# Delta-rule scan of a hybrid block: chunk states by three products, values projected by tokens

**Profile.** How to read it: one execution, slowest core, us unless ns; L and a number is a source line. 1 busy time by engine, 2 the same in 40 slices (tenths; PEclk the granted TensorE clock), 3 DMA queues, 4 the chain that set the end, 5 groups by cost and what they waited for, 6 DMA issues and landing times.

```text
span 481.6 us, 11409 instructions; the slowest of 8 cores (470.2 to 481.6 us)
## 1 busy us (share of the span) xinstructions
PE 417.6 (87%) x4718; PEld 353.6 (73%) x4718; DVE 315.9 (66%) x821; ACT 193.0 (40%) x356; POOL 123.1 (26%) x92
## 2 busy tenths in 40 slices
PE   1889998997996977788979998899868999999992
PEld 0667775675675757677868887788868999999991
DVE  2857688997699688478673434642347767667672
ACT  4846556772235542243234443044024323323232
POOL 2425373433220005012021100000003453544541
PEclk9999999999997996999799999959989999999995
DMA  8973122122021541300020001019973999999211
GB/s 222 320 258 109 45 88 87 44 88 88 22 68 44 162 147 45 90 3 4 3 67 3 5 3 47 1 51 320 299 246 126 301 345 321 306 338 314 96 44 44
DMA packets 19635, 62.78 MB, mean 130 GB/s; under 512 B 2104, under 2 KB 3264, under 8 KB 19584
## 3 DMA queue, kind: packets, MB, share of 16 engines
q1 hardware_dynamic: 19584, 62.06, 39.7%
HBM read 61.52 MB, written 0.52 MB: 129 GB/s over the span
## 4 chain that ended last, share of the span: by engine, by line
PE 58%; DVE 27%; issue 6%; ACT 4%; DMA 2%; POOLq 0%; POOL 0%; SPq 0%; DVEq 0%; ACTq 0%
PE bank L912 16%; PE bank L923 6%; PE bank L491 3%; PE bank L655 3%; PE bank L872 3%; DVE s_MKA L1465 3%; DVE s_outer L1395 2%; PE bank L572 2%; DVE s_Tblk L1399 2%; PE bank L458 2%; PE bank L676 2%; PE bank L598 2%; PE bank L460 2%; DVE s_xsq L1239 2%; PE bank L459 2%
## 5 line engine op out<-in xcount | busy, mean ns | idle before, releaser
L1756 POOL TENSOR_TENSOR s_wlo<-s_draw,s_whi 128x1024 fp32r<-128x1024 f32 x15 | 35.4, 2358 | 126.9 <-ACT s_whi L1215 126.9
L1703 POOL TENSOR_TENSOR s_wlo<-s_raw,s_whi 128x1024 fp32r<-128x1024 f32 x18 | 43.8, 2434 | 59.0 <-ACT s_whi L969 58.9
L458 PE MATMUL bank<-s_xhi,s_whi 128*128 128x512 f32 x136 | 55.5, 408 | 2.9 <-DVE s_xlo L1260 2.2
L912 PE MATMUL bank<-s_xn,s_far 128*128 128x130 f32 x448 | 53.9, 279 | 3.8 <-ACT s_xn L1197 3.8
L912 PEld LDWEIGHTS bank<-s_xn,s_far 128*128 128x128 f32 x448 | 53.4, 193 | 5.0 <-issue 3.9
L460 PE MATMUL bank<-s_xhi,s_wlo 128*128 128x512 f32 x136 | 53.3, 392 | 0.0
L459 PE MATMUL bank<-s_xlo,s_whi 128*128 128x512 f32 x136 | 53.0, 390 | 0.0
L458 PEld LDWEIGHTS bank<-s_xhi,s_whi 128*128 128x128 f32 x136 | 25.6, 188 | 14.1 <-issue 5.5
L491 PEld LDWEIGHTS bank<-s_xraw,s_raw 128*128 128x128 f32 x176 | 26.7, 222 | 8.8 <-issue 7.9
L491 PE MATMUL bank<-s_xraw,s_raw 128*128 128x131 f32 (+2 forms) x176 | 29.8, 332 | 3.4 <-DVE s_vbuf L1280 3.4
L1465 DVE TENSOR_TENSOR s_MKA<-bank,s_cst 64x256 f32<-64x256 f32 x32 | 13.5, 422 | 25.5 <-PE bank L598 24.7
(11 more groups left out here) (282 smaller groups left out, 944.8 us busy)
## 6 DMA issues: line engine op xcount, KB each, us to landing
s_raw<-in_units SPq DMA_DIRECT2D x49, 512.0 KB, 4.8
s_far<-in_units SPq DMA_DIRECT2D x32, 512.0 KB, 7.2
s_draw<-in_units SPq DMA_DIRECT2D x22, 512.0 KB, 5.8
s_xraw<-in_x SPq DMA_DIRECT2D x8, 512.0 KB, 12.8
s_table<-in_table SPq DMA_DIRECT2D x1, 768.0 KB, 4.1
s_x_own<-in_x SPq DMA_DIRECT2D x1, 520.0 KB, 3.8
s_gend<-in_gend SPq DMA_DIRECT2D x1, 512.0 KB, 15.1
out<-s_y SPq DMA_DIRECT2D x2, 256.0 KB, 2.3
```

The lines of the kernel that those rows point to most:

```text
L458: e.matmul(bank[u % 4][:], hi[:, k, :], xhi[h][:, k, :], start=k == 0, stop=False)
L912: m = e.matmul(bank[n % 4][:, 0:OT], w[:, k, :], xn2[:, k, :], start=k == 0, stop=k == KT - 1)
L1703: e.tensor_tensor(wlo[u % SPLITS][:], slot(SPLIT[u])[:], whi[u % SPLITS][:].bitcast(F32), ALU.subtract).then_inc(lo_made, 1)
L1756: e.tensor_tensor(dlo[j % DRAWS][:], draw[j % DRAWS][:], dhi[j % DRAWS][:].bitcast(F32), ALU.subtract).then_inc(dlo_made, 1)
```

**Timings so far.**

- time, median of 3 runs: 484.67 us (482.53 to 514.62)
- profiled execution, its own time: 483.49 us
- its span on the slowest core (others 470.2 to 478.6): 481.6 us
- TensorE busy: 417.6 us (87%)
- VectorE busy: 315.9 us (66%)
- ScalarE busy: 193.0 us (40%)
- GpSimd busy: 123.1 us (26%)
- chain that ended last: TensorE 58%, VectorE 27% of the span
- L655, TensorE, the solving products: 96 instructions from 225 to 345 us, 301 ns each, 13.6 us busy
- L1395, VectorE, products of the inverse: 118, 24.4 us in all
- L1703, GpSimd, low part of the weights, 128x1024: 18, 2434 ns each

**Reference program.**

```python
prev = jnp.pad(p[:, :-1], ((0, 0), (1, 0), (0, 0)))      # the frame before
p = p + (prev - p) * mu                                   # mixed with it
r, k, v, wd, ad, gd = jnp.split(p, RWKV_SPLITS, axis=-1)
...
def step(state, inp):                                     # state (B,H,Dv,Dk)
    r_t, w_t, k_t, v_t, kk_t, a_t = inp
    sa = jnp.einsum('bhvk,bhk->bhv', state, -kk_t)
    state = (state * w_t[:, :, None, :]
             + sa[..., None] * (kk_t * a_t)[:, :, None, :]
             + v_t[..., None] * k_t[:, :, None, :])
    return state, jnp.einsum('bhvk,bhk->bhv', state, r_t)
```

**Change tried.** The scan steps the state chunk by chunk, with three products for each: X (A times the state, added to the values' part), U (the inverse times X), S (B times U, added to the keys' part). MKA, X, U and S are made of 64x64 products that go round the four quadrants of the array (FOUR). K alone is turned by 128x128 transposes, B by products with a unit matrix; A and V are not turned. The decay of A and of the state is applied by GpSimd. The results of X and U are copied in two halves: by ScalarE alone for chunks 0 to 5, by ScalarE and VectorE from chunk 6 on (`shared`). The scores of the attention move from the last tile to tiles 3 to 6. The value blocks are projected with the frames on the partitions, copied by ScalarE, shifted by one frame by DMA within SBUF, and mixed by GpSimd; the order of the inverse's parts on VectorE changes with the new list.

```diff
-        INVERT_AT = {0: {0: 0, 2: 1, 6: 2, 8: 3, 9: 4}, 1: {0: 5, 2: 6, 6: 7, 8: 8, 9: 9}, 2: {0: 10, 2: 11, 6: 12, 8: 13, 9: 14}}
-        SCAN = [("X1", 0)]
...
+        FOUR = [(e_, g, q) for q in range(2) for e_, g in ((0, 0), (1, 1), (0, 1), (1, 0))]
...
+        def shared(n):
+            return n >= 2 * BATCH - 2
...
+        PARTS = 30
+        INVERT_AT = {("MKA", 1): 4, ("S", 0): 4, ("S", 1): 4, ("MKA", 2): 1, ("S", 2): 4, ("S", 3): 4, ("MKA", 3): 1, ("S", 4): 4, ("S", 5): 4}
+        SCAN = []
+        parts_done = 0
         for t in range(TILES):
...
-                parts = [("ROW_A", t + 1), ("EXPAND", t + 1), ("ZTA", t), ("ROW_V", t + 1), ("MN0", t), ("MKA", t + 1), ("ROW_K", t + 1), ("MN1", t)]
-                parts += ([("W", t + 1)] if merge else []) + [("ROW_B", t + 1), ("REC0", t)]
-                parts += [("VALUES", t), ("U", t)] if t == LAST - 1 else []
-                parts += [("X1", t + 1)] + ([("T21", t + 1)] if merge else []) + [("REC1", t)]
+            n = 2 * t
+            if t < LAST:
+                merge = t + 1 >= BATCH
+                steps = [("X", n), ("MKA", t + 1), ("U", n), ("VALUES", n), ("S", n), ("K", t + 1)] + ([("W", t + 1)] if merge else [])
+                steps += [("X", n + 1)] + ([("T21", t + 1), ("SCORES", t + 1 - BATCH)] if merge else [])
+                steps += [("U", n + 1), ("VALUES", n + 1), ("S", n + 1), ("B", t + 1)]
             else:
-                parts = [("SCORES", 0), ("RT", t), ("ZTA", t), ("SCORES", 1), ("MN0", t), ("MR", 0), ("SCORES", 2), ("MN1", t), ("SCORES", 3),
-                         ("MR", 1), ("REC0", t), ("U", t), ("SCORES_HALO", t), ("MR_HALO", t)]
...
-                parts = [x for n, part in enumerate(parts) for x in [part] + ([("INVERT", INVERT_AT[t][n])] if n in INVERT_AT[t] else [])]
-            SCAN += parts
+                steps = [("RT", t), ("X", n), ("MRK", 0), ("U", n), ("VALUES", n), ("S", n), ("MRB", 0), ("X", n + 1), ("MR_HALO", 0), ("Y_STATE", 0),
+                         ("U", n + 1), ("V_OWN", 0), ("SCORES_HALO", 0)]
+            for step in steps:
+                SCAN.append(step)
+                if step in INVERT_AT:
+                    SCAN.append(("INVERT", (parts_done, parts_done + INVERT_AT[step])))
+                    parts_done += INVERT_AT[step]
...
+            def previous_values(h, j):
+                e.wait_ge(value_kept, BATCH * h + j + 1)
+                if h and j == 0:
+                    e.wait_ge(projected, len(SPLIT))
+                    e.wait_ge(value_shifted[3], 32)
+                    e.dma_start(Vprev[1][0][0:1, :], spread[0:1].rearrange("p a b -> p (a b)")).then_inc(value_shifted[0], 16)
+                e.dma_start(Vprev[h][j][1:P, :], Vtok[h][0:P - 1, j, :]).then_inc(value_shifted[j], 16)
+                if j < BATCH - 1:
+                    e.dma_start(Vprev[h][j + 1][0:1, :], Vtok[h][P - 1:P, j, :]).then_inc(value_shifted[j], 16)
+                elif h == 0:
+                    e.wait_ge(pool_sem, 1)
+                    e.dma_start(spread[0:1].rearrange("p a b -> p (a b)"), Vtok[h][P - 1:P, j, :]).then_inc(value_shifted[j], 16)
...
+            def value_unit(u, between={}):
+                h, i = u // len(MAIN), u % len(MAIN) - MIXED
+                e.wait_ge(lo_made, u + 1)
+                hi = whi[u % SPLITS][:].rearrange("p (k n) -> p k n", k=2)
+                lo = wlo[u % SPLITS][:].rearrange("p (k n) -> p k n", k=2)
+                for j in range(BATCH):
+                    if i == 0:
+                        e.wait_ge(shifted, MIXED * h + 2 + j)
+                    ts, b = slice(P * j, P * j + P), value_bank(h, j)
+                    for k in range(2):
+                        e.matmul(b[:], xhi[h][:, 2 * i + k, ts], hi[:, k, :], start=i == 0 and k == 0, stop=False)
+                        e.matmul(b[:], xlo[h][:, 2 * i + k, ts], hi[:, k, :], start=False, stop=False)
+                        m = e.matmul(b[:], xhi[h][:, 2 * i + k, ts], lo[:, k, :], start=False, stop=i == 3 and k == 1)
+                    if j == BATCH - 1:
+                        m.then_inc(projected, 1)
+                    elif i == 3:
+                        m.then_inc(value_out, 1)
+                    if j in between:
+                        products_G(between[j])
...
+            def values(n):
+                t, c, m = n // 2, n % 2, n + 1
+                if n < 0:
+                    e.wait_ge(mka_kept, 2)
+                    e.wait_ge(shifted, SH + 5)
+                    e.wait_ge(t21_kept, BATCH)
+                    e.wait_ge(value_mixed, 1)
+                else:
+                    for i in range(2):
+                        e.wait_ge(X_kept[i], n + 1)
+                    e.wait_ge(K_kept, t + 1)
+                if n >= 0 and c and t < LAST:
+                    e.wait_ge(mka_kept, 2 * t + 4)
+                    e.wait_ge(value_mixed, t + 2)
+                for e_, g, q in FOUR:
+                    p = 2 * q + g
+                    hs = slice(CH * (2 * p + e_), CH * (2 * p + e_) + CH)
+                    if m < CHUNKS:
+                        T, C = m // 2, m % 2
+                        k = e.matmul(bank[e_][rows_of(g), CH * q:CH * q + CH], MKA[T % 2][rows_of(C), e_, p, :],
+                                     Vtok[T // BATCH][rows_of(C), T % BATCH, hs], start=q == 0, stop=False, skip_group_check=True)
+                    if 0 <= n < CHUNKS - 1:
+                        k = e.matmul(bank[6 + q][rows_of(e_), CH * g:CH * g + CH], Kt[t % 2][rows_of(c), hs],
+                                 Vtok[t // BATCH][rows_of(c), t % BATCH, hs], start=g == e_, stop=False, skip_group_check=True)
+                k.then_inc(*((X_out, 1) if n < 0 else (values_out, 1)))
...
+            def chain_X(n):
+                if n == 0:
+                    return
+                t, c = n // 2, n % 2
+                e.wait_ge(A_decayed, n)
+                e.wait_ge(values_out, n)
+                for e_, g, q in FOUR:
+                    if (e_, g) == (0, 0):
+                        e.wait_ge(S_kept[q], n)
+                    m = e.matmul(bank[e_][rows_of(g), CH * q:CH * q + CH], Ad[t % 2][rows_of(e_), 2 * q + g, c, :],
+                                 Hs[n % 2][rows_of(e_), 2 * q + g, :], start=False, stop=True, skip_group_check=True)
+                m.then_inc(X_out, 1)
...
+            def chain_U(n):
+                t, c = n // 2, n % 2
                 e.wait_ge(expanded, t + 1)
                 e.wait_ge(t21_kept, t + 1)
...
+                for i in range(2):
+                    e.wait_ge(X_kept[i], n + 1)
+                for e_ in range(2):
+                    for g, q in ((0, 0), (1, 1), (0, 1), (1, 0)):
+                        m = e.matmul(bank[2 + g][rows_of(q), CH * e_:CH * e_ + CH], Tfull[t % 2][rows_of(g), 4 * e_ + 2 * c + q, :],
+                                     Xs[rows_of(g), e_, q, :], start=True, stop=True, skip_group_check=True)
+                m.then_inc(U_out, 1)
+            def chain_S(n):
+                t, c = n // 2, n % 2
+                e.wait_ge(B_kept, 2 * t + 2)
+                e.wait_ge(values_out, n + 1)
+                for i in range(2):
+                    e.wait_ge(U_kept[i], n + 1)
+                for g in range(2):
+                    for e_, q in ((0, 0), (1, 1), (0, 1), (1, 0)):
+                        m = e.matmul(bank[6 + q][rows_of(e_), CH * g:CH * g + CH], Bt[t % 2][rows_of(q), e_, 2 * c + g, :],
+                                     Us[n % 4][rows_of(q), g, e_, :], start=False, stop=True, skip_group_check=True)
+                m.then_inc(S_out, 1)
...
+            def kept_values(h, j):
+                e.wait_ge(*((value_out, 3 * h + j + 1) if j < BATCH - 1 else (projected, len(MAIN) * (h + 1))))
+                scale = {} if h else {"scale": rtok[:, j:j + 1]}
+                e.activation(Vtok[h][:, j, :], value_bank(h, j)[:], ACT.Copy, **scale).then_inc(value_kept, 1)
...
+            def kept_X(n, i):
+                e.wait_ge(X_out, n + 1)
+                if n:
+                    e.wait_ge(U_out, n)
+                e.activation(Xs[:, i], bank[i][:, 0:P].rearrange("p (a n) -> p a n", a=2), ACT.Copy).then_inc(X_kept[i], 1)
+            def kept_U(n, i):
+                e.wait_ge(U_out, n + 1)
+                e.activation(Us[n % 4][:, i], bank[2 + i][:, 0:P].rearrange("p (a n) -> p a n", a=2), ACT.Copy).then_inc(U_kept[i], 1)
...
+                elif step == "X":
+                    for i in range(1 if shared(t) else 2):
+                        kept_X(t, i)
                 elif step == "U":
...
+                    for i in range(1 if shared(t) else 2):
+                        kept_U(t, i)
...
+            def kept_X(n):
+                e.wait_ge(X_out, n + 1)
+                if n:
+                    e.wait_ge(U_out, n)
+                e.tensor_copy(Xs[:, 1], bank[1][:, 0:P].rearrange("p (a n) -> p a n", a=2)).then_inc(X_kept[1], 1)
+            def kept_U(n):
```

(168 more changed lines are left out.)

610 lines of the change are left out of this document (284 added, 326 removed).

**After the run.** New time over old: 1.1245, so slower.

The changed kernel is slower: 547.4 us (median of 9 runs, 542.7 to 553.5) against 485.7 us, a ratio of 1.1245 with a 95% interval from 1.1158 to 1.1332. The forecast was 461 us. The profiled execution took 546.1 us, its span 544.2 us on core 6.

What follows compares the result with a forecast made beforehand. The scan was taken as bound by VectorE in the first tiles and TensorE from 250 to 292 us. Savings of 10, 4, 9 and 1 us sum to 24; 484.7 less 24 gives 460.7, likeliest 461, range 448 to 477 us.

Steps and rivals of the forecast that it cites:

- The projection stays bound by TensorE ... I put both together at 1 us saved.: Before the scan: as many matmuls, VectorE relieved, GpSimd given 24 passes of 128x512; together 1 us saved.
- Tiles 0 to 2 stay bound by VectorE: 4 us saved.: First tiles of the scan: VectorE sets the pace and loses the four-piece masking and the maps; 4 us saved.
- A late tile takes 8.7 us instead of 11.2: Scan from 250 to 292 us, bound by TensorE: 7.5 us of work plus 1.2 us a tile; four save 10 us.
- 1.2 us of waits: Late tiles: added per tile for three new round trips a chunk through a copy, mostly filled by other products.
- From 292 to 321 us 9 us saved: Scan's end: earlier scores, no separate corrections, fewer output products, but a wait for the softmax; 9 us saved.
- 23 us for the whole scan: Scan savings together: 10 us in four late tiles, 4 us in tiles 0 to 2, 9 us from 292 to 321 us.
- The way to the other side: Scan and its start: unfilled round trips, and GpSimd's mixing delaying the scan some 5 us; 488 us, chance of slower 0.06.
- round trips that fill nothing: Scan chunks: each of 48 products costs about 2.1 us with copy and semaphores, so chunks take about as long as before.

**Why the prediction was wrong.**

**The main cause.** The loss comes from how the values are shifted by one frame: eight DMA copies of 127 rows within SBUF, each of which ran on one of the sixteen DMA engines, at 24 to 26 GB/s and 6.5% of the engines' time. At that rate the four of the second half need about 42 us. The weights of the core's own units were issued behind them on the same queue, and all compute engines stood still from 180 to 200 us; TensorE of core 0 waited 34.6 us in one piece. With each copy issued as 112 and 15 rows, all else equal, the kernel went from 547.4 to 493.2 us, and without any copies to 491.6 us. On the die that took less, the spans went from 525.4 to 484.6 us: 40.8 of the 54.2 us are the copies' own delay. With whole copies in the second half alone these spans were 522.0 us, so those four copies are 37.4 of the 40.8 us. The other 13 us of the 54 are the slower die, which fell further behind beside whole copies; why was not settled.

**The second cause** is the mixing of the values on GpSimd: with its 24 passes cut to one column the kernel with split copies went from 493.2 to 476.1 us, 17.0 us less (21.6 us on the die that took less).

**"The projection stays bound by TensorE ... I put both together at 1 us saved."** This is the step that failed: it put the relief of VectorE and the 24 new passes of GpSimd, together, at 1 us saved before the scan. On core 0 the second inverse began 61.2 us later (267.0 instead of 205.8 us). Two terms of the sum were missing in it. The DMA copies had no term at all, neither for how 127 rows are dealt out to the engines, nor for what stood behind them in the queue of SyncE. And GpSimd's 24 passes of 128x512 were not priced at what they take from VectorE: the two slow each other. VectorE's product for bt took 1,782 ns beside the mixing and 682 ns without it, and GpSimd's passes 1,262 ns at the least and 1,596 in the median, in a stretch in which VectorE was nearly full. With the copies split and the mixing cut to one column the second inverse of core 0 began at 204.5 us, 1.3 us earlier than before: so the two terms cover the whole loss there.

**"Tiles 0 to 2 stay bound by VectorE: 4 us saved."** Right. The stretch from the start to the end of the second inverse went from 42.9 to 37.9 us, with VectorE busy 37.15 of the 37.9.

**"A late tile takes 8.7 us instead of 11.2", four of them 10 us saved.** Right in direction, too far in size. On core 0 of the changed kernel the three tiles behind the second inverse took 11.3 us at a granted clock of 0.73, then 10.4 and 9.2 us at 1.00: 30.9 us where the kernel before took 34.2. The forecast counted 1.2 us of waits over TensorE's 7.5 us of work. The fastest tile had 7.3 us of work and 1.9 us of waits, and the forecast had no term for a lower clock. With the copies split the trace showed a chain of 4.4 us from the kept state over GpSimd and VectorE to the copy of U. Taking GpSimd's part out of it brought a late tile at the full clock from 9.2 to between 8.7 and 9.1 us and left the kernel's time the same within its spread, because the merging with its copies on ScalarE comes next.

**"From 292 to 321 us 9 us saved", and 23 us for the whole scan.** From the last masking of MKA to the copy of the outputs core 0 took 27.2 us instead of 33.7, so 6.5 us saved. Both inverse and late stages together went on core 0 from 115.0 to 96.3 us, and to 96.8 us with the split copies: 18 to 19 us saved. In the median of the eight cores it was 14 us (112.4 to 98.3 us). The softmax was exposed as forecast: TensorE waited 5.3 us for the copy of the outputs, which ScalarE makes right after its exponentials.

**The way to the other side** gave a slower kernel for the wrong reason: round trips that fill nothing. The scan got faster. Of its two parts only the mixing on GpSimd was real, with 17 us instead of 5. Its 488 us has no full working either: 484.7 and 5 make 489.7.

**The clock.** TensorE's clock was granted at 0.50 (1.2 GHz) while it stood still and at 0.59 beside the second inverse of core 0, against 0.92 there before. The standstill isn't what lowered it beside the inverse: with the copies split and the mixing cut to one column, without any standstill, it was 0.59 there too. Nor did it lengthen the scan: that took 96.3 us on core 0 with the standstill and 96.8 us without. Of the 39.4 us by which the second inverse of core 0 came later with whole copies than with split ones (267.0 and 227.6 us), 34.6 are the wait for the weights and 3.0 the later end of the projection. In the new scan TensorE is busy for 21.5 to 23.3 of 37.9 us beside the second inverse, where it was busy for 35.4 of 42.9 before. With the split copies the mean clock was 0.88 to 0.91, against 0.94 to 0.98 before, and the first late tile took 13.5 us on core 5, at 0.50:

```profile
230.40:268.30 37.90, 21.47 (x659) 18.03 (x652) 37.14 (x140) 8.52 (x32) 17.50 (x24) 0.68 0.01 2
268.30:282.00 13.70, 12.57 (x318) 10.89 (x321) 4.57 (x16) 3.01 (x9) 3.97 (x8) 0.50 0.01 2
```

**What to carry to other kernels.**

Look at the number of rows of every DMA before its bytes: here a copy of 127 rows was one engine's work, 112 and 15 rows were several engines', and what stood behind it in the same queue waited with it. Work moved to GpSimd came free only where VectorE had slack as well; where both read SBUF, price it by what VectorE loses (here 682 ns grew to 1,782). When an experiment takes a chain away and nothing moves, read the new chain before looking for noise.

**What the runs showed of the hardware that was not expected.**

- A copy of 127 rows of 2 KB within SBUF ran at 24 to 26 GB/s and 6.5% of sixteen engines, one after the other; the same bytes as 112 and 15 rows landed in 2.5 and 2.4 us.
- The harm reached past the copies: the issue of a one-row copy of 2 KB took 4 to 10 us of the issuing queue, and weights that were waited for behind the last copy needed 20.6 us, where the median of that core's weight copies was 6.6 us.
- A GpSimd pass of 1.3 to 1.6 us lengthened VectorE's product from 682 to 1,782 ns, and GpSimd's own decay of the state, 620 ns as a rule, took 3,427 ns at its longest, beside the unbroken short passes of the inverse on VectorE.
- While TensorE did nothing, from 180 to 200 us, its clock was granted at 0.50; beside the second inverse, where it was busy for 23.25 of 37.90 us, the mean was 0.59.
